# Expert retrieval on one core: four gathered quads in each of eight groups, and the gathered tile's layer norm one group earlier

**Profile.** One profiled execution on the slowest core, in us unless ns is written; L12 is line 12 of the kernel. 1 busy time (PEld: TensorE's weight loads), 2 busy tenths in 40 slices (PEclk: granted clock), 3 DMA queues, 4 the chain that ended last, 5 costly groups with the idle time before them and its releaser, 6 DMA issues.

```text
span 1705.8 us, 23135 instructions
## 1 busy us (share of the span) xinstructions
PE 1616.3 (95%) x8238; PEld 1372.2 (80%) x8238; DVE 1320.6 (77%) x2726; ACT 689.8 (40%) x1036; POOL 657.5 (39%) x450
## 2 busy tenths in 40 slices
PE   3999999994999999999998999999989999999996
PEld 3887777774899999999997998998966677676775
DVE  7479776888489899979957988988965555556689
ACT  3334565424334345545453343343233333333332
POOL 2000000002035778687744743844714432332311
PEclk9999999997999999999999999999999999999999
DMA  7423224462676657577789988988979999999962
GB/s 271 167 82 124 87 99 163 148 208 76 238 259 200 174 163 186 156 220 175 209 246 349 371 331 319 390 318 328 327 259 381 404 361 356 341 383 366 351 238 81
DMA packets 181682, 422.29 MB, mean 248 GB/s; under 512 B 33600, under 2 KB 66496, under 8 KB 181568
## 3 DMA queue, kind: packets, MB, share of 16 engines
q1 hardware_dynamic: 91472, 264.44, 43.6%
q0 software_dynamic: 57200, 139.58, 24.2%
q10 hardware_dynamic: 32896, 16.78, 3.5%
HBM read 375.55 MB, written 45.15 MB: 247 GB/s over the span
## 4 chain that ended last, share of the span: by engine, by line
PE 72%; DVE 20%; DMA 4%; ACT 2%; issue 2%; DVEq 0%; POOL 0%; SPq 0%; ACTq 0%; POOLq 0%
PE bank L1686 21%; PE bank L1687 21%; PE bank L1688 21%; PE bank L1965 3%; DVE one L1474 2%; DVE wlo L1306 2%; DVE one L1472 2%; DVE one L1476 2%; DMA gates_by_key<-stage 1%; DVE raw L996 1%; DMA vraw<-in_v_tab_dram 1%; PE bank L1914 1%; PE bank L1779 1%; PE bank L1764 1%; DVE stats L1007 1%
## 5 line engine op out<-in xcount | busy, mean ns | idle before, releaser
L1686 PE MATMUL bank<-act_hi,whi 128*128 128x384 f32 (+1 forms) x1352 | 482.1, 357 | 11.6 <-ACT gelz L872 4.3
L1687 PE MATMUL bank<-act_lo,whi 128*128 128x384 f32 (+1 forms) x1352 | 473.4, 350 | 0.0
L1688 PE MATMUL bank<-act_hi,wlo 128*128 128x384 f32 (+1 forms) x1352 | 473.3, 350 | 0.0
L1686 PE MATMUL bank<-vhi,eh 128*128 128x512 f32 x768 | 304.7, 397 | 8.8 <-DVE vlo L1514 8.8
L1687 PE MATMUL bank<-vlo,eh 128*128 128x512 f32 x768 | 301.2, 392 | 0.0
L1688 PE MATMUL bank<-vhi,el 128*128 128x512 f32 x768 | 300.5, 391 | 0.0
L1686 PEld LDWEIGHTS bank<-act_hi,whi 128*128 128x128 f32 x1352 | 256.3, 190 | 28.6 <-issue 9.2
L1514 DVE TENSOR_TENSOR vlo<-vraw,vhi 128x512 fp32r<-128x512 f32 x256 | 176.3, 698 | 126.4 <-ACT vhi L925 125.7
L1687 PEld LDWEIGHTS bank<-act_lo,whi 128*128 128x128 f32 x1352 | 256.2, 190 | 14.3
L1688 PEld LDWEIGHTS bank<-act_hi,wlo 128*128 128x128 f32 x1352 | 255.8, 189 | 13.3
L662 POOL DMA_INDIRECT gates_by_key<-selW,selS x128 | 237.9, 1859 | 68.2 <-issue 46.6
(11 more groups left out here) (235 smaller groups left out, 1993.6 us busy)
## 6 DMA issues: line engine op xcount, KB each, us to landing
raw<-in_u_t_dram SPq DMA_DIRECT2D x128, 512.0 KB, 6.3
vraw<-in_v_tab_dram SPq DMA_DIRECT2D x256, 256.0 KB, 6.3
raw<-in_wblk_dram SPq DMA_DIRECT2D x61, 512.0 KB, 4.1
raw<-in_w_modt_dram SPq DMA_DIRECT2D x48, 512.0 KB, 4.0
gring<-gates_by_key SPq DMA_DIRECT2D x32, 768.0 KB, 8.5
gates_by_key<-stage ACTq DMA_DIRECT2D x8, 2048.0 KB, 11.4
gelu_ahead<-gelz SPq DMA_DIRECT2D x20, 768.0 KB, 4.2
gback<-gelu_ahead SPq DMA_DIRECT2D x40, 384.0 KB, 6.9
```

Of the source, the lines that this page charges most:

```text
L1686: mm(o, wh, mh, start=start, stop=False)
L1687: mm(o, wh, ml, start=False, stop=False)
L1688: return mm(o, wl, mh, start=False, stop=stop)
```

**Starting point.**

| | before |
|---|---|
| time, median of 3 runs | 1709.74 us (1708.85 to 1710.78) |
| the profiled execution: time / span | 1707.66 / 1705.8 us |
| TensorE busy | 1616.3 us, 95% |
| VectorE busy | 1320.6 us, 77% |
| ScalarE busy | 689.8 us, 40% |
| chain that ended last | PE 72%, DVE 20%, DMA 4%, ACT 2% |

**Computes.**

```python
a = einsum('thkd,td->thk', take(u_tab, e_idx), u2)   # 8 heads x 16 experts of a token
wgt = gelu(a) * gates
y_p = einsum('thk,thkd->td', wgt, take(v_tab, e_idx))
x = layer_norm(ALPHA * x + (1.0 + g2) * y_p, ln2_g, ln2_b)
```

**Modification.** Quads go four to a group in groups 5 to 12, so groups 13 and 14 have none. The gathered tile's residual, its statistics and its scaling move on VectorE from chunks 4 and 5 of group 15's first half to steps 2 and 4 of group 14's second half, and ScalarE's square root for it moves along.

```diff
 # ScalarE, group(g)
                     part_v(g, k + 3, last)
-                    if last and k == 6:
-                        root(5, slice(TD, TT))
...
                         part_w(GR * g + GR + k - 1, k - 1)
+                    if g == NG - 2 and k == 4:
+                        root(5, slice(TD, TT))
 # VectorE, group(g)
-                    if last and k == 4:
-                        dve.wait_ge(quad_mm, QUAD)
-                        own_rows(0)
-                    if last and k == 5:
-                        scales(own_rows(1), 5, ts=slice(TD, TT), meanwhile=lambda: centred(acc, xfin, rows2, TD))
...
                             low_w(g + 1, k - 1)
+                    if g == NG - 2 and k == 2:
+                        dve.wait_ge(quad_mm, QUAD)
+                        own_rows(0)
+                    if g == NG - 2 and k == 4:
+                        scales(own_rows(1), 5, ts=slice(TD, TT), meanwhile=lambda: centred(acc, xfin, rows2, TD))
 # TensorE, beside(g, half, k)
                 r = g - V_GROUP
-                four = 0 <= r < 2
-                first = 4 * r if r < 2 else 8 + 3 * (r - 2)
-                if 0 <= r and (k in (3, 7) if half == 0 or four else k == 4):
-                    i = first + 2 * half + (k == 7)
-                    if i < QUAD:
-                        quad(i)
+                if 0 <= r < QUAD // 4 and k in (3, 7):
+                    quad(4 * r + 2 * half + (k == 7))
```

**Forecast.** TensorE bounds the kernel up to group 13, then VectorE's fixed order decides: 6.3 + 6.9 - 2.1 = 11.1 us later at the sum, 9.3 us at the five last vlo. It predicted 1718.5 us, range 1713.5 to 1723.

**Effect.** The edit cost 0.84% of the run time.

The changed kernel took 1724.22 us (median of 4 runs, 1722.63 to 1725.35) beside 1709.3 us for the kernel before on the same chip: a ratio of 1.0084, 95% interval 1.0072 to 1.0096, 14.9 us slower. The forecast had the direction, but not the size: 1718.5 us, and a range that ended at 1723.

A forecast was written before the change was run, and what follows sets the result against it.

The forecast's parts named there:

- The fuller groups will be fed: Groups given four quads: TensorE has no gap, as in groups 5 and 6; a quad costs about 2.1 us wherever it stands.
- TensorE enters group 14 6.3 us later: Start of group 14: three quads of 2.1 us taken out, so TensorE enters 6.3 us later and runs it 6.3 us faster.
- VectorE's own stretch over group 14 grows by 6.9 - 2.1 us: VectorE in group 14: the gathered tile's block adds 6.9 us, and only two waits on vhi, 1.17 and 0.92 us, go.
- The tail gives back about 1.8 us: Group 15: the 6.9 us return only in part, as TensorE still runs five 2.04 us chunks; five last vlo 9.3 us late.
- The forecast's other side: Group 14: block fits VectorE's short waits, TensorE never stalls, five vlo start 2 to 3 us earlier; about 1707 us; faster 0.05.

**Why the prediction was right in direction and short in size.**

**The main cause.** VectorE works through one fixed order, and in group 14 that order became much longer than TensorE's. TensorE lost three quads there (6.3 us) and would run the group in 32.6 us. VectorE gained the gathered tile's block (6.9 us) and took 43.4 us, against 39.0 before, counted from its sum over group 13's second half to its sum over group 14's. TensorE then waited for vlo, 4.73 and 2.64 us at two chunks of group 15, and everything behind came late. It was shown by halves. With only the quads moved, VectorE took 36.6 us and the kernel was 8.8 us slower; VectorE is busy in 31.9 of these, less than TensorE's 32.6, and by its rows the waits for ScalarE's eh in its order make it the longer one. With only the block moved, and with it one of group 14's three quads, to group 13, VectorE took 46.7 us (3.2 of them waits for vhi) and the kernel was 8.3 us slower; with both, 14.9. With the block in group 13's first half VectorE was back at 36.6 us and the time at 1717.51 us, that of the quads alone.

**"The fuller groups will be fed": missed in one group.** In groups 7 to 11 it held: from 1299 to 1545 us TensorE was busy without a gap. In group 12 four quads' gathers met 3 MB of last inputs, VectorE waited 3.50 us for a transfer of gates, and TensorE then 3.04 us for the row of gains. It had waited 1.10 us there in the kernel before, a gap that the forecast had overlooked. Loading those inputs a group later took the wait away and about 3.5 us off the changed kernel's time. The forecast's term for this was zero; it should have been 1.9 us.

**"TensorE enters group 14 6.3 us later": mis-sized.** TensorE entered it 8.85 us later, with this matmul:

```profile
1626.91 0.39 PE L1686 MATMUL bank<-vhi,eh 128*128 128x512 f32 x1
```

In the kernel before it was this one:

```profile
1618.06 0.39 PE L1686 MATMUL bank<-vhi,eh 128*128 128x512 f32 x1
```

Beside the three quads there are the 1.9 us just named and 0.6 us by which TensorE was already late behind the first gathered quad (1270.44 against 1269.87), before any of the change acts: that quad took 2.75 us in this execution and 1.92 in that of the kernel before, and why is open. VectorE began its group 14 later still, by 10.3 us (1628.55 against 1618.24), since it was 1.6 us behind TensorE there and 0.2 us before. These 1.5 us came in group 13: it lost its quads too, and VectorE's second half of it took 1628.55 - 1610.09 = 18.5 us where TensorE needs 8 x 2.04 = 16.3. They go with the quads: with only the quads moved VectorE was the same 1.6 us behind (its sum at 1628.88, TensorE's entry at 1627.25), and with the quads kept in group 13 it was ahead of TensorE there (its sum at 1618.67, TensorE's entry at 1620.20).

**"VectorE's own stretch over group 14 grows by 6.9 - 2.1 us": right.** 4.8 was forecast and 43.4 - 39.0 = 4.4 measured; the two waits of VectorE on vhi that were to vanish did.

**"The tail gives back about 1.8 us": failed.** The five last vlo were forecast 9.3 us late, after 11.1 at the sum; they were 14.7 us late at both. The forecast ran the five chunks of group 15 between them at 2.04 us each, the full clock, and had no term for a lower one. After a wait of 2.64 us TensorE ran 9 matmuls in 3.4 us at a granted clock of 0.50, 1.2 GHz; with its wait filled by matmuls nobody reads, the clock stayed at 1.00 and the stretch was 1.6 us shorter. The Trainium skill says in "TensorE: Matmul & The Clock Gate", Part 1: The HAM clock gate, that a monitor sets the clock by how busy the engine has been recently, and only ever to one of two levels. The trace agrees: 0.50 and 1.00 are the steady levels of these stretches.

Together: 1.9 (transfers) + 0.6 (first quad) + 1.5 (VectorE's lag from group 13) - 0.4 (its stretch) + 1.8 (tail) = 5.4 us, which is the difference between 9.3 and 14.7. Of the 1.8 us the clock is 1.6. (The forecast's own sum, 9.3 us on 1709.7, comes to 1719.0; it stated 1718.5.)

**The forecast's other side, the block hidden in VectorE's short waits** (1707 us), did not come. These waits lie between a weight's multiplication and its low part, 0.59 us each, and an instruction that stands later in the order cannot fill them. The gathered tile's block stood between steps and added its full length: seven waits of 0.59 us are still there with it.

**What to carry to other kernels.**

Work between the chunks of a matmul engine can be another engine's slack: before moving it, add up the in-order program of the engine that feeds the chunks, group by group, against the matmul time that remains. Its waits for other engines count in this sum: here 31.9 us of VectorE's work took 36.6 us. A piece of the tail that moves forward is only free where its engine idles, and it pays at the end only if the matmuls behind it are not late themselves. A stall can be dearer than its length, for the matmuls behind it may run at the lower clock: behind a wait of 2.64 us this cost another 1.6 us here.

**What the runs showed of the hardware that was not expected.**

The clock does not follow from the length of a wait alone. In the kernel before, matmul starts were 3.2 us apart at the wait of 2.82 us for vlo (1676.03 and 1679.24), and the stretch behind it ran at full clock:

```profile
1679.20:1693.60 14.40, 14.36 (x63) 11.74 (x63) 13.81 (x28) 1.56 (x3) 1.94 (x1) 1.00 0.09 38
```

In the changed kernel a shorter gap, 1675.50 to 1678.53, was followed by 3.4 us at 0.50; a longer low stretch had ended 3.2 us before it. With only the quads moved, two waits of only 0.18 and 1.79 us (1686.83 and 1689.59) were followed by this stretch:

```profile
1690.20:1693.20 3.00, 3.00 (x9) 2.32 (x8) 2.97 (x5) 0.00 (x0) 0.00 (x0) 0.50 0.30 123
```

Why the clock dropped behind these and not behind the wait of 2.82 us in the kernel before stays open.

VectorE slows down beside GpSimd. The same instruction in the changed kernel, once alone and once while GpSimd adds two SBUF tiles (its row is in the second fence):

```profile
1702.93 1.27 DVE L1036 SCALAR_TENSOR_TENSOR acc<-xfin,mv,rows 128x1024 f32<-128x1024 f32 x1
...
1707.77 2.33 DVE L1036 SCALAR_TENSOR_TENSOR acc<-xfin,mv,rows 128x1024 f32<-128x1024 f32 x1
```

```profile
1706.63 2.39 POOL L694 TENSOR_TENSOR xfin<-acc,rows 128x1024 f32<-128x1024 f32 x1 [11.22 <-ACT acc L976]
```

The Trainium skill names this in "GPSIMD Engine Reference", 1. Specifications: the two engines contend when a VectorE instruction has two SBUF inputs. The trace agrees, 2.33 us against 1.27. It hits both kernels alike (the five vlo beside GpSimd's first such addition took 4.99 us before and 5.27 after), so it explains at most 0.3 us of the difference.
